# Two-layer conv and retention encoder on 8 cores: v projection spread among head pairs, bulk transfers on ScalarE's queue, stage switches interleaved, later weights cast to bf16 in DRAM

**Profiler page.** One profiled execution on the slowest core, in us unless ns is written; L12 is line 12 of the kernel. 1 busy time (PEld: TensorE's weight loads), 2 busy tenths in 40 slices (PEclk: granted clock), 3 DMA queues, 4 the chain that ended last, 5 costly groups with the idle time before them and its releaser, 6 DMA issues.

```text
span 5558.1 us, 98779 instructions; the slowest of 8 cores (5522.7 to 5558.1 us)
## 1 busy us (share of the span) xinstructions
PE 5064.4 (91%) x35352; PEld 2852.3 (51%) x35352; DVE 2635.9 (47%) x6850; ACT 1659.7 (30%) x4195; POOL 41.0 (1%) x81
## 2 busy tenths in 40 slices
PE   2999979899999999999986999799989989999999
PEld 1655545555555666544444555455555556665444
DVE  2566635665564111167753444365565541112444
ACT  1343324434433111132222333244434421111111
POOL 0000000000000000000000000000000000000000
PEclk7999989999999999999998999899999999999999
DMA  7656591101106333755585454701100262225664
GB/s 151 152 161 161 143 185 41 39 24 39 39 25 140 103 86 86 165 193 197 198 201 130 108 125 107 153 30 39 39 31 33 61 142 96 86 95 154 197 188 164
DMA packets 223794, 626.57 MB, mean 113 GB/s; under 512 B 27418, under 2 KB 162202, under 8 KB 179534
## 3 DMA queue, kind: packets, MB, share of 16 engines
q1 hardware_dynamic: 212222, 540.52, 33.0%
q0 software_dynamic: 11088, 79.74, 8.7%
HBM read 505.34 MB, written 194.58 MB: 126 GB/s over the span
## 4 chain that ended last, share of the span: by engine, by line
PE 71%; DVE 10%; DMA 7%; issue 5%; ACT 5%; SPq 1%; DVEq 0%; ACTq 0%; POOLq 0%
PE bk L405 44%; PE bk L1217 9%; PE bk L1005 7%; PE bk L1118 4%; PE bk L603 4%; DMA ud<-arena 4%; ACT arena L922 2%; DVE arena L1167 1%; ACT arena L421 1%; DMA arena<-ccT 1%; DVE arena L426 1%; DVE arena L795 1%; DMA arena<-wall 1%; DVE arena L791 1%; PE bk L842 1%
## 5 line engine op out<-in xcount | busy, mean ns | idle before, releaser
L405 PE MATMUL bk<-arena 128*128 128x384 bf16 x16896 | 2906.6, 332 | 92.2 <-DMA arena<-hTd 53.5
L405 PEld LDWEIGHTS bk<-arena 128*128 128x128 bf16 x16896 | 1656.7, 99 | 1232.6 <-issue 223.5
L1217 PE MATMUL bk<-arena 128*128 128x512 bf16 x4224 | 927.3, 380 | 20.4 <-DMA arena<-wall 20.4
L1217 PEld LDWEIGHTS bk<-arena 128*128 128x128 bf16 x4224 | 411.9, 98 | 508.9 <-issue 28.4
L1005 PE MATMUL bk<-arena 128*128 128x512 bf16 (+1 forms) x2176 | 487.4, 381 | 0.0
L791 DVE TENSOR_TENSOR arena<-bk,arena 128x384 bf16<-128x384 f32 x704 | 352.9, 551 | 195.4 <-PE bk L405 192.2
L1227 ACT ACTIVATE arena<-bk 128x512 bf16<-128x512 f32 x264 | 157.6, 597 | 780.6 <-DVE arena L1223 780.6
L1122 DVE TENSOR_TENSOR arena<-bk,arena 128x384 bf16<-128x384 f32 x176 | 98.2, 558 | 573.4 <-PE bk L1118 573.4
L1005 PEld LDWEIGHTS bk<-arena 128*128 128x128 bf16 (+1 forms) x2176 | 211.2, 99 | 240.5 <-issue 8.0
L603 PE MATMUL bk<-arena 128*32 128x384 bf16 (+2 forms) x6144 | 273.0, 323 | 66.9 <-DMA arena<-ud 65.8
L1223 DVE TENSOR_TENSOR arena<-bk,arena 128x512 f32<-128x512 f32 x264 | 181.8, 689 | 235.0 <-PE bk L1217 233.9
(11 more groups left out here) (85 smaller groups left out, 3802.7 us busy)
## 6 DMA issues: line engine op xcount, KB each, us to landing
arena<-hTd SPq DMA_DIRECT2D x55, 1536.0 KB, 8.7
arena<-wall POOLq DMA_DIRECT2D x76, 1024.0 KB, 18.4
arena<-xin SPq DMA_DIRECT2D x66, 1024.0 KB, 6.7
arena<-ud SPq DMA_DIRECT2D x320, 195.5 KB, 4.8
hTd<-arena SPq DMA_DIRECT2D x22, 1536.0 KB, 10.9
ymd<-arena SPq DMA_DIRECT2D x44, 768.0 KB, 5.1
arena<-ymd SPq DMA_DIRECT2D x22, 1536.0 KB, 13.6
x<-arena SPq DMA_DIRECT2D x33, 1024.0 KB, 8.9
```

Of the source, the lines that this page charges most:

```text
L405: r = e.matmul(bank[b][:, :NT], lhsT=wv[:, kc, cc * 128:(cc + 1) * 128], rhs=hTb[hb][:, kc, :], start=(kc == 0), stop=(kc == 15))
L1217: r = e.matmul(bank[b][:], lhsT=ymv[z][:, kc, s * 128:(s + 1) * 128], rhs=wv[kc // 8][:, kc % 8, :], start=(kc == 0), stop=(kc == 15))
```

**Timings so far.**

- median of 3 runs: 5568.73 us (5565.67 to 5954.15)
- profiled execution: 5559.72 us; span of its slowest core 5558.1 us
- TensorE matmul busy: 5064.4 us (91%), 35352 matmuls
- VectorE busy: 2635.9 us (47%)
- ScalarE busy: 1659.7 us (30%)
- chain that ended last: PE 71%, DVE 10%, DMA 7%, issue 5%, ACT 5%
- DRAM: read 505.34 MB, written 194.58 MB
- weight loads: 76, 1024 KB each on the bf16 side, median 18.4 us to landing

**Reference program.**

```
def mixer(h, pos, conv_buf, R0, w_in, conv_w, conv_b, ln_w, ln_b, w_pw, gn_w, w_out, log_g):
    z = h @ w_in                                   # [B, T, 7168]
    a, a_gate, g_conv, q, k, v, g_ret = split(z)   # 1024 columns each
    u = a * sigmoid(a_gate)
    c, new_buf = causal_dwconv(u, conv_buf, conv_w, conv_b)      # 31 taps
    y_conv = silu(g_conv) * (silu(layer_norm(c, ln_w, ln_b)) @ w_pw)
    o, R = retention(rotary(q), rotary(k) * 128 ** -0.5, v, R0, log_g)   # 8 heads of 128
    y_ret = silu(g_ret) * (group_norm(o) * gn_w)
    return concat([y_conv, y_ret]) @ w_out, new_buf, R

for l in range(2):                                 # D_MODEL = 2048
    h = rms_norm(x, norm_pre[l])
    x = x + rms_norm(mixer(h, ...), norm_post[l])
```

**Modification.** In stage 2 the v groups of tile n+1 are computed between the head pairs of tile n, where they stood in a block ahead of the pairs; in a pair the mask product now comes before the state update, two steps later than the transpose of the keys. The last tile's convolution is done in four steps among the first v groups of stage 2. In stage 1 the convolutions go two at a time and the normalization is pipelined over the three row blocks. Loads of x, stores of h, x and y are issued by ScalarE. The convolution's history of layer 1 is written later, in one transfer per layer. The first 8 weight slabs are cast as they are loaded; the other 68 are first cast from f32 to bf16, DRAM to DRAM, then loaded as bf16. In stage 4 the first tile goes column group by column group.

```diff
+    wb = dint("wb", [2, NSLAB, 128, SLABW], BF16)
...
+                direct = wp[0] <= 8
                 after = [wops[-4]] if len(wops) >= 4 else []
-                wops.append(S.add("pool", lambda e, l=l, i=i, s=s: [e.dma_start(out=wslot[s], in_=wall[l, i])],
-                                  writes=kws(s), dma_sem=f"ws{s}", ndma=1, after=after))
+                wops.append(S.add("pool", lambda e, l=l, i=i, s=s, src=(wall if direct else wb): [
+                    e.dma_start(out=wslot[s], in_=src[l, i])], reads=[] if direct else [("wb", l, i)],
+                    writes=kws(s), dma_sem=f"ws{s}", ndma=1, after=after))
+        def convert(k=1):
+            for _ in range(k):
...
+                l, i, _s = WSEQ[cvn[0]]
+                cvn[0] += 1
+                pes = [j for j in range(len(S.ops) - 1, -1, -1) if S.ops[j]["eng"] == "pe"][:1]
+                z = len(cvops) % 2
+                cvops.append(S.add("pool", lambda e, l=l, i=i: [e.dma_start(out=wb[l, i], in_=wall[l, i])],
+                                   writes=[("wb", l, i)], dma_sem=f"cv{z}", ndma=1, after=pes + cvops[-2:-1]))
...  store_h, load_x0, load_x4 and the store of resid:
-            S.add("sp", lambda e: [e.dma_start(out=hTd[l, n], in_=v16(HT0 + 12288 * hb, 16 * NT))],
+            S.add("act", lambda e: [e.dma_start(out=hTd[l, n], in_=v16(HT0 + 12288 * hb, 16 * NT))],
...  stage_a0:
-            for s in range(NSUB):
-                r, kr = a_stats(xb0[s], kxb0(s), hm0[i], khm0(i), s)
-                yield
-                a_scale(xb0[s], kxb0(s), hm0[i], khm0(i), r, kr)
-                if n + 1 < NTILE:
-                    load_x0(n + 1, s)
-                yield
-                yield
-                a_tr(0, s, hm0[i], khm0(i), 0, hb)
-                yield
-                a_tr(0, s, hm0[i], khm0(i), 1, hb)
+            stats(0)
+            yield
+            scale(0)
+            yield
+            load(0)
+            stats(1)
+            yield
+            tr(0, 0)
+            scale(1)
+            yield
+            tr(0, 1)
+            load(1)
+            yield
+            tr(1, 0)
+            stats(2)
...  conv_hist, once for each layer:
+            S.add("sp", lambda e: [e.dma_start(out=cc, in_=ccT[l])], writes=kCF(0) + kCF(1), dma_sem="cc", ndma=1)
+            S.add("dve", lambda e: e.memset(v16(X_AC, 8 * W), 0.0), writes=kk)
...
+            S.add("sp", lambda e: [e.dma_start(out=ud[l][:, :, 0:W].rearrange("c p w -> p c w"), in_=hh)],
+                  reads=kk, writes=[("udh", l)], dma_sem="uh", ndma=1)
...  phase1:
-                        if n > 0 and 1 <= gi <= 8:
+                        if n > 0 and gi in (2, 4, 6, 8):
+                            conv(l, tiles[n - 1], gi - 2)
                             conv(l, tiles[n - 1], gi - 1)
+                        if l == 0 and n == 0 and gi == 8:
+                            conv_hist(1)
+                        if 0 < n < NTILE - 1 and gi in (5, 13):
+                            convert()
...
-            for cb in range(8):
-                conv(l, T, cb)
             def end():
+                for j in range(4):
+                    conv(l, T, 2 * j)
+                    conv(l, T, 2 * j + 1)
+                    yield
                 yield from ln_chain(l, T)
...  ret_pair, after the transpose of the keys and its copy:
+            yield
+            yield
+            (mask product of both heads, moved here from behind the state update)
             yield
             (state update of both heads)
-            yield
-            (mask product of both heads)
             yield
             yield
...  phase2:
+            for vi in range(8):
+                vgroup(tiles[0], hb, vi)
             for n, T in enumerate(tiles):
-                (the v groups of tile n)
                 for p in range(4):
                     for w in range(2):
                         bA = fm_group(l, i, 0, hb)
                         tick()
+                        if p == 0 and w == 0:
+                            load_h(l, 0 if T.last else n + 1, hn)
+                        if not T.last and n > 0 and w == 0 and p in (1, 3):
+                            convert()
                         bB = fm_group(l, i, 1, hb)
                         rotary(kq[ki][w], ki, w, bA, bB, w, n)
...
                         tick()
+                        if not T.last and (w == 1 or p >= 2):
+                            vgroup(tiles[n + 1], hn, vi)
+                            vi += 1
...  phase3:
+                    if i in (20, 24) and 0 < n < NTILE - 1:
+                        convert()
...  phase4:
-                if T.last and l == 0:
+                if T.first or (T.last and l == 0):
                     order = [(s, cg) for cg in range(4) for s in range(NSUB)]
```

More of the change, by code:

```diff
@@ L74 @@
 R_KQ = X0 + 36864
-R_RP = X0 + 46080
-R_MASK = X0 + 50176
+R_MASK = X0 + 46080
+R_RP = X0 + 50176
 R_SM = X0 + 54272
@@ L369, in pump @@
                 cur[(l, i)] = s
+                direct = wp[0] <= 8
+                assert direct or cvn[0] >= wp[0], (wp[0], cvn[0])
                 after = [wops[-4]] if len(wops) >= 4 else []
-                wops.append(S.add("pool", lambda e, l=l, i=i, s=s: [e.dma_start(out=wslot[s], in_=wall[l, i])],
-                                  writes=kws(s), dma_sem=f"ws{s}", ndma=1, after=after))
+                wops.append(S.add("pool", lambda e, l=l, i=i, s=s, src=(wall if direct else wb): [
+                    e.dma_start(out=wslot[s], in_=src[l, i])], reads=[] if direct else [("wb", l, i)],
+                    writes=kws(s), dma_sem=f"ws{s}", ndma=1, after=after))
+        cvn = [8]
+        cvops = []
+        def convert(k=1):
+            for _ in range(k):
+                if cvn[0] >= len(WSEQ):
+                    return
+                l, i, _s = WSEQ[cvn[0]]
[4 more added lines that the diff above has]
+                                   writes=[("wb", l, i)], dma_sem=f"cv{z}", ndma=1, after=pes + cvops[-2:-1]))
         def rel(*slots):
@@ L459, in load_x0, with stats, scale, load @@
             r0 = n * NT + s * 128
-            S.add("sp", lambda e: [e.dma_start(out=xb0[s], in_=xin[r0:r0 + 128, :])],
+            S.add("act", lambda e: [e.dma_start(out=xb0[s], in_=xin[r0:r0 + 128, :])],
                   writes=kxb0(s), dma_sem=f"x{s}", ndma=1)
         def stage_a0(n, hb):
-            for s in range(NSUB):
-                i = s % 2
-                r, kr = a_stats(xb0[s], kxb0(s), hm0[i], khm0(i), s)
-                yield
-                a_scale(xb0[s], kxb0(s), hm0[i], khm0(i), r, kr)
-                if n + 1 < NTILE:
-                    load_x0(n + 1, s)
-                yield
-                yield
-                a_tr(0, s, hm0[i], khm0(i), 0, hb)
-                yield
-                a_tr(0, s, hm0[i], khm0(i), 1, hb)
-                if s + 1 < NSUB:
-                    yield
+            rr = [None] * NSUB
+            def stats(k):
+                rr[k] = a_stats(xb0[k], kxb0(k), hm0[k % 2], khm0(k % 2), k)
+            def scale(k):
+                a_scale(xb0[k], kxb0(k), hm0[k % 2], khm0(k % 2), *rr[k])
+            def load(k):
+                if n + 1 < NTILE:
+                    load_x0(n + 1, k)
+            def tr(k, hf):
+                a_tr(0, k, hm0[k % 2], khm0(k % 2), hf, hb)
+            stats(0)
[14 more added lines that the diff above has]
+            yield
+            tr(1, 1)
+            scale(2)
+            yield
+            load(2)
+            yield
+            tr(2, 0)
+            yield
+            tr(2, 1)
+            yield
             store_h(0, n, hb)
@@ L527, in u4v, with conv_hist @@
             return v16(X_U4 + U4S * i, NJ * 2 * w).rearrange("p (c g w) -> p c g w", c=2, g=NJ)
-        def conv_hist():
+        def conv_hist(l):
             cc = v32(X_CF, 2 * 8 * HS).rearrange("p (b c w) -> p b c w", b=2, c=8)
[L531 to L545, removed]
+            W = 2 * SEG + HS
+            hh = v16(X_AC, 8 * W).rearrange("p (c w) -> p c w", c=8)
+            kk = [k for c in range(8) for k in kACT(c)]
+            S.add("sp", lambda e: [e.dma_start(out=cc, in_=ccT[l])], writes=kCF(0) + kCF(1), dma_sem="cc", ndma=1)
+            S.add("dve", lambda e: e.memset(v16(X_AC, 8 * W), 0.0), writes=kk)
+            for b in range(2):
+                S.add("dve", lambda e, b=b: e.tensor_scalar(
+                    out=hh[:, :, SEG * b:SEG * b + HS], in0=cc[:, b], scalar1=2.0, scalar2=None, op0=ALU.mult),
+                    reads=kCF(0) + kCF(1), writes=kk)
+            S.add("sp", lambda e: [e.dma_start(out=ud[l][:, :, 0:W].rearrange("c p w -> p c w"), in_=hh)],
+                  reads=kk, writes=[("udh", l)], dma_sem="uh", ndma=1)
         def build_wc(l):
@@ L567, in u_out @@
                                 in_=ub[z][:, :, NSMP:NT])],
-                    reads=kUB(z), writes=[("ud", l, n, p)], dma_sem=f"uo{z}", ndma=3)
```

(92 more changed lines are left out.)

**Effect.** The kernel now needs 6.7% less time.

The change makes the kernel faster: the ratio of the times is 0.9328, 95% interval [0.9287, 0.9369], so 5,194 us by the 5,568.7 of before. (The plain median of the four executions, 5342.6 us, holds two in which the cores of one die were granted a lower clock; the ratio leaves those out.)

What follows compares the result with a forecast made beforehand. The prediction took TensorE as the bound, busy 5064 of 5558 us, the rest nearly all named waits. Savings of 125 + 50 + 35 + 12 + 40 + 20 = 282 us gave 5,290 us, range 5,200 to 5,430.

Steps and rivals of the forecast that it cites:

- the retention stage: Retention stage: the key-value matmul's 157.5 us of waiting for ScalarE's copy of the transposed keys would give 125 us back.
- I add nothing for the granted clock: Retention stage: granted clock 0.96; no gain was counted for it, though a denser engine may raise it.
- Stage switches: Where stages change: waits for the convolution's history, h and weights would give back 50, 35 and 12 us.
- the h wait: Stage switch: loads of h, 53.5 us of waiting, stuck behind stores on one queue, would give 35 us.
- The weight wait: Stage switch: 20.4 us of waiting for weights would give 12 us, with half the bytes to land.
- The convolution term: Last convolution's 65.8 us wait for its history from DRAM, spread over the next stage's v groups, would give 50 us.
- Normalization: Layer 0: a step between most transposes or projections and what they wait for (125.4 and 32.1 us) would give 40 us.
- The start: Kernel start: second history load leaves the chain, the first no longer queues behind row loads; 20 us.
- The way to slower: All 88 tile passes: ScalarE's waits delay emptying PSUM, copies crowd history reads; about 5 us each, near 5,730 us; slower 0.03.

**Why the prediction was right in direction and mechanism, and too small.**

The forecast was 5,290 us with a range of 5,200 to 5,430; the ratio of 0.9328 [0.9287, 0.9369] puts the kernel at 5,194 us (5,172 to 5,217), just under it. It had summed 282 us of waits; 374 us came back.

- **Main cause, the retention stage.** It was said that the key-value matmul's 157.5 us of waiting for ScalarE's copy of the keys would give 125 us, and nothing was added for the granted clock. With the retention stage's two edits alone the kernel ran at 0.956 [0.9513, 0.9608], some 245 us; in the profiles the two retention stages are 236.6 us shorter. The mechanism was right, the term was mis-sized: it counted the idle time and left out the slow matmuls behind it. Behind an idle 3.05 us the next group of 16 took 3.98 us instead of 2.76, at a granted clock of 0.67 where it was 1.00 ahead of the wait. Over both stages 84.8 us of busy time went, with the same matmuls, and 151.8 us of idle time; 65 of the 84.8 are groups that were slow behind the waits. The step that failed is the prediction's "I add nothing for the granted clock", said of a row that showed 0.96: the term measured 237 us, not 125.
- **Why the wait existed** was read only half. One projection group between transpose and state update was named as the cause. The trace shows the copy of the keys starting 4.9 us late on ScalarE, behind six squares of the previous pair's output, which had waited for VectorE's reduce, which stood behind the rotary operations. The new order of steps in a pair alone gave 0.9654 and left 54.7 us of shorter waits for VectorE; the spread v groups alone gave 0.981 and left 88.6 us of waiting for the copy, now mostly behind the scaling of the previous pair's output (71.0 us). With both, the key-value matmul waits for the copy no more. They overlap (3.5% and 1.9% make 5.4%, together 4.4%).
- **Stage switches** were put at 50 us for the convolution's wait, 35 for h and 12 for the weights: 97. On the slowest core the waits fell by 36.4, 41.2 and 20.4: 98. The sum is right by luck in part, for the reasons given were not the ones that count. Without the bf16 copies, all else as after, the kernel is 1.3% slower (0.9446 against 0.9328): TensorE's wait for h is back (47.6 us as a mean over the cores, before 45.3, after 7.7), the convolution's wait is 36.5 (59.0, 16.4), and a 128 KB store at the switch takes 35.4 us instead of 7.5. The queue, which the prediction had named as the reason for the h wait ("stuck behind stores on one queue"), is not shown to matter: with the bulk transfers back on SyncE the wait for h was 9.3 us. The weight wait, which was to shrink "with half the bytes to land", is gone with f32 slabs too (0.1 us); the likely reason, the column order of stage 4's first tile, was not run alone. The convolution term fell short because the copies slow the small history transfers in mid-stage: two new waits of 13.3 and 10.9 us on the slowest core.
- **Normalization** was to give 40 us and gave 10.4 by itself: projections waiting for the transposed tile fell from 32.1 to 4.6 us, but the transposes' other waits, besides the one of 67.1 us at the start, rose from 58.3 to 75.4. Of those 58.3 us, 31.0 lay in the first 35 us of the kernel and 24.6 in stage 4 of layer 0, so the new order in stage 1 could hardly reach them. Stage 4's rose to 43.8, 9.4 of it in the first tile, which now goes column by column, so that three residual chains come at once (a reading of the code, not run alone). That stage is 7.1 us longer.
- **The start** was to give 20 us: its wait fell from 67.1 to 50.5, so 16.6. The second history load left the chain, but beside the f32 slabs the load of the convolution's weights took 47.05 us, no less than the first history load before (43.4).
- **Not forecast at all:** two convolutions at a time. In stage 1 of layer 1 a tile took 55.13 us and takes 54.25, with no wait in either: two groups and two convolutions in turn take 8.26 us, paired 8.05. In 20 tiles that makes 18 us of busy time by estimate.
- **The way to slower** (ScalarE stalling on its issues in every tile, copies crowding the history reads) was real in its second half only, at 24.2 us of waiting on the slowest core, and did not outweigh the copies' gain: with them the kernel is still 66 us faster than without.

**What to carry to other kernels.**

Price a wait of TensorE with the matmuls behind it, not with its idle time alone: look at the group that follows and compare it with the same group elsewhere; here it added 1.2 us to a wait of 3.05 us, and a stage's granted clock under 1.00 was the sign. When a small step of one engine is late, read what stands ahead of it in that engine's order: a new order of the steps in a pair, without any other change, was worth 3.5%. Then read it again, for another step of the same engine may have moved into the gap, as the scaling did when the v groups alone were spread. If weights are reloaded at a stage switch, look at what their bytes do to the small transfers beside them (here 35.4 us for a store that took 7.5 beside bf16 slabs); casting them earlier, in stages that leave the DMA engines idle, gave 1.3% here, while another queue for the bulk transfers gave nothing that could be told apart.

**What the runs showed of the hardware that was not expected.**

- TensorE slows behind some waits and not behind others, and the length of the wait alone doesn't tell which. In the kernel before, all 44 waits of 2.5 us or more were followed by a slow group (3.98 and 4.10 us instead of 2.76 behind 3.05 and 2.51), and the 18 waits of 1.66 to 1.82 us by groups at their usual 3.62; but behind four of 1.04 to 1.90 us in the stages' first tiles, each with another wait of 0.55 us right after it, the groups were slow. With the v groups alone spread, 24 waits were 2.18 to 2.68 us long: behind 12 of them the next group was slow (4.05 to 4.44 us), behind the other 12, one of 2.68 us among them, it took its usual 2.76. With waits of at most 2.1 us adding up to 13.7 us in a window of 350, the granted clock read 1.00; with the longer ones, 33.4 us in the same window, 0.96.
- With TensorE 96% busy on all 8 cores in the profiled execution, they were granted 0.986 to 0.988 of 2.4 GHz over the whole span.
- Switching between 128-row projections and the 32-column convolutions costs about 0.1 us each way, by estimate: two projection groups and two convolutions in turn take 8.26 us, with four switches, and paired 8.05, with two.
